# The second weight chunk behind the experts, split beside the sums of the norm there

## What was changed

For the two norms that stand behind a mixture of experts (`norm1.0` ahead of `diff`, `normffn0a` ahead of `ffn0a`), the split of the second chunk moves. On ScalarE it now stands behind the eight squares and ahead of the root; on VectorE behind the copy of the parts and ahead of the inverse. The first step of the two loops leaves it out. Nothing else is moved, and no instruction is added or removed.

```diff
-        AFTER_MOE = ("norm1.0", "normffn0a")
+
+        AFTER_MOE = {"norm1.0": "diff", "normffn0a": "ffn0a"}
...
                 for j in range(SQUARED.get(name, 0), KT):
                     square(name, X, x_key(x_at, j), j, n)
+                if name in AFTER_MOE:
+                    split_hi((AFTER_MOE[name], 1))
                 root(n)
...
                     if c == 0 and name in NEXT.values():
                         split_hi((name, 2))
-                    elif c == 1 and name in NEXT.values():
+                    elif c == 1 and name in NEXT.values() or (c, name) == (0, "diff"):
                         pass
...
                     if at == 0 and name in NEXT.values():
                         split_hi((name, 2))
-                    elif at in (1, 2) and name in NEXT.values():
+                    elif at in (1, 2) and name in NEXT.values() or (at, name) == (0, "ffn0a"):
                         pass
...
                 if stage[0] in AFTER_MOE:
                     dve.wait_ge(*W("product", "parts"))
                     dve.tensor_copy(quad[3][:, 0:n], sums_bank(stage[0])[:, 0:n]).then_inc(*T("parts", 0))
+                    split_lo((AFTER_MOE[stage[0]], 1))
                 dve.wait_ge(*W("rms", 0))
...
```

## The computation

```python
def first_block(x, ...):                     # 256 tokens, D_MODEL = 1024
    for l in range(2):
        h = _rms(x, norm1[l]) * (1.0 + sc1) + sh1
        y = _mlstm_mixer(h, ...) if l == 0 else _diff_attention(h, ...)   # begins with h @ w_in
        x = x + g1 * y
        h = _rms(x, norm2[l]) * (1.0 + sc2) + sh2
        x = x + g2 * _grouped_moe(h, ...)
    return x

def _diff_attention(h, ...):
    proj = h @ w_in                          # 1024 x 3072, here "diff"
    ...

def hybrid_layer(h, hc, ...):                # 256 tokens and 256 tokens of context
    h = post(h, swiglu(pre(h, m, 0, 0), ffn_wi[0], ffn_wo[0]), m, 0, 1, 0.5)   # here "ffn0a"
    ...

def pre(t, mm, i, gi):
    return rms_norm(t, g[gi]) * (1 + mm[:, :, i + 1]) + mm[:, :, i]
```

## Baseline

| | |
|---|---|
| median of three runs | 2966.7 us |
| the profiled execution | 2967.55 us, span 2965.7 us |
| TensorE busy | 2844.3 us (96%) |
| VectorE busy | 1787.7 us (60%) |
| ScalarE busy | 1159.8 us (39%) |
| DMA, mean | 182 GB/s |
| chain that ended last | TensorE 87%, VectorE 5%, ScalarE 3%, DMA 2% |
| mean granted TensorE clock | 0.974 of full speed |

### One profiled run, no edit

How to read it: one execution, slowest core, us unless ns; L and a number is a source line. 1 busy time by engine, 2 the same in 40 slices (tenths; PEclk the granted TensorE clock), 3 DMA queues, 4 the chain that set the end, 5 groups by cost and what they waited for, 6 DMA issues and landing times.

```text
span 2965.7 us, 39600 instructions
## 1 busy us (share of the span) xinstructions
PE 2844.3 (96%) x16556; PEld 2364.4 (80%) x16556; DVE 1787.7 (60%) x2652; ACT 1159.8 (39%) x1552; POOL 177.4 (6%) x161
## 2 busy tenths in 40 slices
PE   6999999998999998999999889999999999998999
PEld 5887678786867786888888668888888888896898
DVE  3545459756543786747662568737678476636644
ACT  3333347534433664222342464222342223436443
POOL 0000000000000000000030122000120000302100
PEclk8989999999899999999999999999999999999999
DMA  7647779746377993444422112434425444231352
GB/s 296 256 171 299 279 296 371 300 170 271 143 270 265 343 358 136 186 136 166 153 94 94 43 44 86 181 133 175 144 93 188 139 165 155 91 120 55 120 189 106
DMA packets 77331, 539.74 MB, mean 182 GB/s; under 512 B 8688, under 2 KB 8944, under 8 KB 16736
## 3 DMA queue, kind: packets, MB, share of 16 engines
q1 hardware_dynamic: 75728, 530.92, 48.3%
q0 software_dynamic: 1424, 6.28, 0.8%
HBM read 536.12 MB, written 1.05 MB: 181 GB/s over the span
## 4 chain that ended last, share of the span: by engine, by line
PE 87%; DVE 5%; ACT 3%; DMA 2%; issue 1%; POOL 0%; SPq 0%; DVEq 0%; ACTq 0%
PE bank L1088 10%; PE bank L1348 9%; PE bank L1349 9%; PE bank L1350 9%; PE bank L1283 4%; PE bank L1383 4%; PE bank L1384 4%; PE bank L1385 4%; PE bank L1285 4%; PE bank L1284 4%; PE bank L1557 2%; PE bank L1308 2%; PE bank L1310 2%; PE bank L1275 2%; PE bank L1309 2%; DMA raw<-in_w_mods 2%
## 5 line engine op out<-in xcount | busy, mean ns | idle before, releaser
L2238 DVE TENSOR_TENSOR w_lo<-raw,w_hi 128x2048 fp32r<-128x2048 f32 (+1 forms) x351 | 772.1, 2202 | 324.4 <-ACT w_hi L1743 323.4
L1743 ACT ACTIVATE w_hi<-raw 128x2048 fp32r<-128x2048 f32 (+1 forms) x351 | 644.7, 1839 | 521.7 <-PE bank L1385 207.2
L1348 PE MATMUL bank<-h_hi,w_hi 128*128 128x512 f32 (+1 forms) x1472 | 527.8, 359 | 18.7 <-DVE h_lo L2409 11.6
L1349 PE MATMUL bank<-h_lo,w_hi 128*128 128x512 f32 (+1 forms) x1472 | 525.0, 357 | 0.0
L1350 PE MATMUL bank<-h_hi,w_lo 128*128 128x512 f32 (+1 forms) x1472 | 524.8, 357 | 0.0
L1348 PEld LDWEIGHTS bank<-h_hi,w_hi 128*128 128x128 f32 x1472 | 280.9, 191 | 62.9 <-DVE h_lo L2409 11.2
L1350 PEld LDWEIGHTS bank<-h_hi,w_lo 128*128 128x128 f32 x1472 | 281.1, 191 | 39.2
L1349 PEld LDWEIGHTS bank<-h_lo,w_hi 128*128 128x128 f32 x1472 | 281.1, 191 | 38.3
L2290 DVE CUSTOM_DVE_ANT_0 bank<-raw,raw 128x1024 f32<-128x1024 f32 x240 | 286.4, 1256 | 0.0
L1984 ACT ACTIVATE quads<-bank 128x512 f32<-128x512 f32 (+1 forms) x88 | 47.9, 544 | 569.2 <-PE bank L1350 569.1
L1383 PE MATMUL bank<-act_hi,w_hi 128*128 128x512 f32 (+1 forms) x594 | 219.5, 370 | 0.0
(11 more groups left out here) (483 smaller groups left out, 4668.9 us busy)
## 6 DMA issues: line engine op xcount, KB each, us to landing
raw<-in_w_experts SPq DMA_DIRECT2D x192, 1024.0 KB, 6.3
raw<-in_w_ffn_in SPq DMA_DIRECT2D x88, 1024.0 KB, 4.8
raw<-in_w_mods SPq DMA_DIRECT2D x60, 1024.0 KB, 7.2
raw<-in_w_wide SPq DMA_DIRECT2D x60, 1024.0 KB, 4.8
raw<-in_w_ffn_out SPq DMA_DIRECT2D x48, 704.0 KB, 4.1
raw<-in_w_c_in SPq DMA_DIRECT2D x20, 1024.0 KB, 4.8
raw<-in_w_a_in SPq DMA_DIRECT2D x12, 1024.0 KB, 5.8
raw<-in_w_b_in SPq DMA_DIRECT2D x12, 1024.0 KB, 5.5
```

What stands on the lines that cost most here:

```text
L1348: pe.matmul(o, hi[:, f, :], h_hi[:, k, cols], start=(k == 0), stop=False)
L1349: pe.matmul(o, hi[:, f, :], h_lo[:, k, cols], start=False, stop=False)
L1743: act.activation(w_hi[pair_of(k)][:, 0:size], raw_of(k)[:, 0:size], ACT.Copy).then_inc(sem("hi_ready"), 1)
L2238: dve.tensor_tensor(w_lo[pair_of(k)][:, 0:size], raw_of(k)[:, 0:size], w_hi[pair_of(k)][:, 0:size].bitcast(F32), ALU.subtract).then_inc(*r ...
```

## Measured

The edit hardly moved the run time (-0.21%).

The kernel after takes 2958.15 us, the median of ten runs (2954.23 to 2965.22), against 2966.13 us before, the median of ten (2960.30 to 2977.70). The two medians lie 8.0 us apart. The estimated ratio is 0.9979 with a 95% interval of 0.9969 to 0.9989, that is 6.2 us faster, with 3.3 to 9.2 us as bounds. The profiled execution of after is the slowest of its ten (2965.22 us, span 2963.4 us), so its span says little. The two stages can still be read to some tenths of a microsecond, if times are counted from a point in the stage that the change does not reach: the first sum of the norm on TensorE. It is at 570.22 and 1134.11 us before, at 571.30 and 1133.85 after.

A forecast was written before the change was run, and what follows sets the result against it. The prediction took TensorE (96% busy) to bound the kernel. At ffn0a 4.47 + 2.2 - 0.5 = 6.2 us gained, less 0.3 at diff, gave 5.9 us: 2960.8 us, range 2957.0 to 2965.3.

The forecast's parts named there:

- the wait at `ffn0a`: At ffn0a, TensorE's wait for the lower half of the second chunk goes entirely: 4.47 us gained.
- the half clock behind it: At ffn0a, the granted clock of 0.50 for 4 us after the wait loses about 2.2 us, counted as gain.
- the lateness of that norm: At normffn0a, the subtraction ahead of the inverse makes the norm and everything behind it late by some 0.5 us.
- the step that failed: At diff, the inverse comes 1.9 us late, unhidden by any engine, against a 1.59 us wait removed: about 0.3 us lost.
- a step that was incomplete: At both places, TensorE waits for the second chunk's lower half because its split is queued behind the norm's tiles.
- The way to no gain: At diff the longer inverse wait drops TensorE's clock (2.2 us), at ffn0a it falls anyway: 2965.2 us; with third-chunk stall, 2967+.

The follow-up runs named there:

- the wait filled with 38 products: Kernel before with 38 unused identity products on TensorE between the first and second chunk of ffn0a, no split moved; 2967.37 us against 2965.33, ratio 1.0000.
- a fill: Kernel before with 19 unused identity products on TensorE between the first and second chunk of ffn0a, no split moved; 2964.22 us against 2965.62, ratio 0.9996.

## Review

### Why the time came out near the forecast, point by point

The measured change is 6.2 us (interval 3.3 to 9.2), the forecast was 5.9, and nearly all of it comes from `ffn0a`: with the split of that chunk alone moved the kernel took 2958.19 us, with both moved 2958.15, and before 2965.3 to 2966.1. That 5.9 lies so near 6.2 is in part luck. The traces have 7.33 us in the two stages, 6.93 at `ffn0a` and 0.40 at `diff`, and all four terms of the forecast erred to the same side: the wait at `ffn0a` (4.47 forecast, 4.63 measured), the half clock behind it (2.2 and 2.50), the lateness of that norm (0.5 and 0.20) and `diff` (0.3 lost, 0.40 gained).

**The main cause.** In the kernel before, TensorE stood still for 4.47 us ahead of the second chunk of `ffn0a`, waiting for the lower half of its weights, and then ran its first eleven or so products at half the granted clock, 0.43 us apart and not 0.23. With the split moved, the stage from the norm's first sum to the Silu behind the second chunk takes 36.22 us in place of 43.15. Of these 6.93 us, 4.43 lie ahead of the chunk's first product (29.57 us behind the first sum before, 25.14 after) and 2.50 behind it (13.58 and 11.08 us). The 4.43 us are 4.63 for the stop, which is the 4.47 us of idle time and the 0.16 us by which one product otherwise overlaps the next, less 0.20 for the later norm. The gain is still 6.93 us at the first root of the norms that follow the feed-forward part, some 335 us later.

**The clock.** The prediction put 2.2 us on the half clock behind the wait; 2.50 us were gained there. That the idle time causes it is shown and not only argued: with the wait left as it was, and TensorE given 4.4 us of products without use in it, the second chunk ran at the full pace (11.22 us in place of 13.58) and the stage was 2.13 us shorter, though VectorE's sums and the transfers ran beside it as before. The Trainium skill, "TensorE: Matmul & The Clock Gate", section "Back-to-back issue gap", gives for an isolated product a gap of N / 1.2 ns while the engine is cold and N / 2.4 + 2.5 ns once warm, 427 and 216 ns for 512 columns; the traces show 0.43 us at half clock, which agrees, and 0.23 us at full, somewhat more, with a weight load for every product.

**The lateness of the norm at `ffn0a`.** The prediction charged 0.5 us for the subtraction that now stands ahead of the inverse. Counted from VectorE's copy, the inverse came 0.31 us later (2.97 us behind it in place of 2.66): ScalarE had finished the upper half before the copy ended, so the subtraction followed the copy at once and only its last part stood out behind the root. Counted from the first sum it is 0.21 us, and 0.20 at the first product, because the copy itself came 0.10 us sooner in that execution.

**`diff`: the step that failed.** The prediction reckoned that the inverse would come 1.9 us late, that no engine would hide it, and that this would outweigh the 1.59 us wait which goes: 0.3 us lost. The inverse did come 1.65 us late, but in the kernel before it had been ready before TensorE was: TensorE was at a row of conditioning weights until about 575.38 us, half a microsecond behind the inverse (574.88). So 0.39 us were hidden, only 1.26 us reached the first product of `diff`, and the second chunk started 0.38 us earlier instead of later. With this half of the change alone the trace has the same 0.4 us gained, constant through the eight head norms that follow, and then no longer to be told from scatter.

**What delayed the split: a step that was incomplete.** The prediction said that the split was queued behind the norm's tiles. That is so for `diff`. At `ffn0a` the tiles were over at 1156.28 us, and ScalarE's split began at 1159.41: between them stood a table load (1.28 us) and the Silu of the wide conditioning rows (1.91 us). With these two alone moved behind the split, and the split left behind the norm, the wait was 1.26 us in place of 4.47, the clock did not fall behind it, and the kernel took 2957.32 us. The stage was 5.89 us shorter, some 5.6 of them by this move and 0.33 because the norm ahead of it, which the move does not reach, ran faster in that execution. The change gains because it steps over this work, much more than because it steps over the norm. The timeline of before has those two instructions between the norm's last tile and the split.

**The way to no gain** that the prediction named was a fall of the clock at `diff` through the longer wait for the inverse. A fall is in the profile after, over the sums of that norm (0.98 from 566 to 572 us, 0.74 from 572 to 578), and in the one with this half of the change alone (0.58 from 568 to 572 us, in a norm that began 3.7 us sooner). The other five profiles, without the move at `diff`, have none there. But it is no effect of the longer wait: it had begun before 572 us, ahead of the moved split (573.30), and the clock was back at 1.00 from 578 us on. In the other profile more than 3 of the 4 us from 568 on were at half clock, so it began ahead of the split there too (569.62). Why it stands in these two profiles alone is not shown. It cost little: it made VectorE's copy 0.45 us later, but the subtraction behind the copy had to wait for ScalarE's upper half anyway. At `ffn0a` the clock was 1.00 through the second chunk, and the third chunk did not stall: its lower half was ready at about 1168 us, before the second chunk ended.

**Why the profiled span shows only 2.3 us.** The gain of the stage is whole, and 5 us are given back further on. Of these, 4.2 are lost in one norm, between a root at 2171.37 us and a table load at 2211.08 us in the kernel before (2164.31 and 2208.26 after). From 2180 to 2190 us TensorE's granted clock was 0.50 in that execution of after, and 0.83 in the one of before. From 2100 to 2200 us the seven profiles have between 0.91 (after) and 0.97 (before, and the wait filled with 38 products), and that stretch of the kernel is not changed. Why it differs there was not tried; the medians have the gain.

### What to carry to other kernels

When an engine waits for a piece of preparation, list everything that stands ahead of that piece in the queue of the engine that makes it: here a table load and an activation not needed yet made 3.1 of the 4.5 us, and moving those two instructions alone had most of the gain with no price in the norm. Price an idle gap on TensorE together with the slow products behind it, here 2.5 us on top of 4.5. And when a step on a chain gets later, look whether the engine that takes its result was free before: a fourth of the lateness at `diff` was hidden by other work.

### What the runs showed of the hardware

- A wait of 1.26 us of TensorE ahead of the second chunk left the granted clock at 1.00, and so did 0.25 us behind a fill; the wait of 4.47 us (4.48 with only diff's chunk moved) was followed by half clock in both profiles that had it. The wait of 1.59 us ahead of the second chunk of `diff` had no fall behind it in the kernel before (1.00 from 586 to 595 us).
- A product of the identity with itself in float32 (128x128) is two instructions and took 0.22 to 0.23 us at full clock: 19 of them 4.40 us, 38 of them 8.4 us.
- The switch of ScalarE's table cost 1.28 us and nothing visible more: in the kernel before the load began 0.02 us behind the last instruction, and the Silu 1.29 us behind the load's start. The Trainium skill, "ScalarE: Activation LUTs", section "What ACT_TABLE_LOAD costs", has 1283 ns for the load, with which this agrees, and a drain of 1380 ns on top, which no row here shows.
- Executions of one program differ by more than this change is worth: the ten of before spread over 17 us, those of after over 11. The stage, counted from a fixed point within it, repeats far better, but not always to 0.01 us: 36.22 and 36.21 us in two kernels with the split moved there, 43.15 and 43.51 in two without. The larger difference goes with TensorE's granted clock in the sums of the norm, which put VectorE's copy of them 4.83 and 5.09 us behind the first sum.
